# The order of flips, projection pieces and exponentials in the forgetting-attention units of a decoder layer

### What is the reference?

```python
proj = x @ w_in[l]
fq = proj[..., OFF_FQ:OFF_FK].reshape(B, S, FOX_HEADS, HEAD_DIM)   # fk, fv alike
sq = rope(proj[..., OFF_SQ:OFF_SK].reshape(B, S, SWA_HEADS, HEAD_DIM), pos)
fox_out = forgetting_attention(fq, fk, fv, ff).reshape(B, S, FOX_W)
swa_out = sliding_window_attention(sq, sk, sv, swa_sinks[l]).reshape(B, S, SWA_QW)
mix = jnp.concatenate([fox_out, swa_out], axis=-1) @ w_out[l]
...
def forgetting_attention(q, k, v, f_logit):
    c = jnp.cumsum(jax.nn.log_sigmoid(f_logit.astype(jnp.float32)), axis=1)
    ...
    for i in range(S // Q_BLOCK):
        q0, q1 = i * Q_BLOCK, (i + 1) * Q_BLOCK
        s = jnp.einsum('bqhd,bkhd->bhqk', q[:, q0:q1], k[:, :q1]) * scale
        bias = c[:, :, q0:q1, None] - c[:, :, None, :q1]
        ...
        p = jax.nn.softmax(s, axis=-1)      # causal
        outs.append(jnp.einsum('bhqk,bkhd->bqhd', p.astype(v.dtype), v[:, :q1]))
```

### What does the change do?

On TensorE the pieces behind a turn now come after the scores of the unit and before the flip, in every pair; before, they came after the flip, except in units 2, 5, 8 and 11 of the last pair (`LAST_FOX_TURNED`, where the behind piece is the first half's rotation), in which they came ahead of the scores. In unit 0 of the last pair one piece stands ahead of the turn and three behind, instead of four ahead. On VectorE, the first half of the rotation follows the copy of the flip. On ScalarE, the exponential of the next unit comes ahead of the chunk's copy, and at the end of a pair ahead of the copy of the last turned block.

```diff
-LAST_FOX_SHARES[0] = (KD // 2, 0)
+LAST_FOX_SHARES[0] = (1, KD // 2 - 1)
...
                 def attend(pair, kp, last=False):          # TensorE
                     done = 0
                     for u in range(UNITS):
-                        ahead, behind = LAST_FOX_SHARES[u] if last else FOX_SHARES[u]
-                        project(pair, kp, last, done, done + ahead)
-                        done += ahead
-                        turn(pair, u)
-                        if u >= 1:
-                            values(pair, kp, u - 1)
-                        elif past(pair):
-                            values(pair - 1, 1 - kp, UNITS - 1)
-                        if last and u in LAST_FOX_TURNED:
-                            project(pair, kp, last, done, done + behind)
-                            done += behind
-                            behind = 0
-                        if u % 2 == 0 and u + 2 < UNITS:
-                            scores(pair, kp, u + 2)
-                        elif u % 2 == 0 and not last:
-                            scores(pair + 1, 1 - kp, 0)
+                        for part, pieces in enumerate(LAST_FOX_SHARES[u] if last else FOX_SHARES[u]):
+                            if last:
+                                for piece in range(done, done + pieces):
+                                    project_swa(piece // (2 * KD + 2), piece // (2 * KD + 2) % 2,
+                                                piece % (2 * KD + 2), piece % (2 * KD + 2) + 1)
+                            else:
+                                project_fox(pair + 1, 1 - kp, done, done + pieces)
+                            done += pieces
+                            if part == 0:
+                                turn(pair, u)
+                                if u >= 1:
+                                    values(pair, kp, u - 1)
+                                elif past(pair):
+                                    values(pair - 1, 1 - kp, UNITS - 1)
+                                if u % 2 == 0 and u + 2 < UNITS:
+                                    scores(pair, kp, u + 2)
+                                elif u % 2 == 0 and not last:
+                                    scores(pair + 1, 1 - kp, 0)
                         if u >= 2 and u % 2 == 0:
                             flip_fox(pair, u)
                         elif u == 0 and past(pair):
                             flip_fox(pair - 1, UNITS)
-                        project(pair, kp, last, done, done + behind)
-                        done += behind
...
                             scale_out(pair - 1, UNITS - 1)  # VectorE
-                        if last and u in LAST_FOX_TURNED:
-                            rope(LAST_FOX_TURNED[u], 0)
                         if u >= 2 and u % 2 == 0:
                             copy_flipped(pair, kp, (u - 2) // 2)
                         elif u == 0 and past(pair):
                             copy_flipped(pair - 1, 1 - kp, TILES - 1)
+                        if last and u in LAST_FOX_TURNED:
+                            rope(LAST_FOX_TURNED[u], 0)
...
                     for u in range(UNITS):                  # ScalarE
+                        if u + 1 < UNITS:
+                            exponentials(pair, u + 1)
+                        elif not last:
+                            exponentials(pair + 1, 0)
+                        if last and u in LAST_FOX_PROJECTED:
+                            copy_raw(*LAST_FOX_PROJECTED[u])
                         if not last and u in FOX_PROJECTED:
                             copy_chunk(pair + 1, 1 - kp, FOX_PROJECTED.index(u))
-                        if u + 1 < UNITS:
-                            exponentials(pair, u + 1)
-                        if last and u in LAST_FOX_PROJECTED:
-                            copy_raw(*LAST_FOX_PROJECTED[u])
                         copy_turned(pair, u)
-                        if u + 1 == UNITS and not last:
-                            exponentials(pair + 1, 0)
```

More of the change, by code:

```diff
@@ L389, in flip_fox @@
                     flip()
[L391 to L398, removed]
                 def attend(pair, kp, last=False):
```

### What did one profiled run look like?

One profiled execution on the slowest core, in us unless ns is written; L12 is line 12 of the kernel. 1 busy time (PEld: TensorE's weight loads), 2 busy tenths in 40 slices (PEclk: granted clock), 3 DMA queues, 4 the chain that ended last, 5 costly groups with the idle time before them and its releaser, 6 DMA issues.

```text
span 2812.0 us, 47353 instructions
## 1 busy us (share of the span) xinstructions
PE 2608.9 (93%) x17459; PEld 1708.1 (61%) x17459; DVE 2269.4 (81%) x4536; ACT 920.2 (33%) x1604; POOL 1300.1 (46%) x867
## 2 busy tenths in 40 slices
PE   8999979999777745999999999999999999999996
PEld 3677646689777734665665665665664664665653
DVE  4244546668999997788888988888988989998898
ACT  3333334521135546332332332332332322332224
POOL 2110010010034441466666666666766666766762
PEclk9999979999878855999999999999999999999998
DMA  4000212320012245999999999999999999999995
GB/s 163 24 16 16 83 60 102 124 83 2 1 61 119 120 187 224 368 375 360 341 362 353 350 363 344 336 367 352 327 368 354 331 351 380 334 372 345 333 334 217
DMA packets 274155, 682.16 MB, mean 243 GB/s; under 512 B 29464, under 2 KB 111896, under 8 KB 269728
## 3 DMA queue, kind: packets, MB, share of 16 engines
q0 software_dynamic: 110592, 402.70, 38.6%
q1 hardware_dynamic: 163360, 276.73, 27.6%
HBM read 622.73 MB, written 56.62 MB: 242 GB/s over the span
## 4 chain that ended last, share of the span: by engine, by line
PE 55%; issue 8%; DVE 8%; POOL 4%; DMA 2%; ACT 1%; SPq 0%; DVEq 0%; POOLq 0%; ACTq 0%
PE o_psum L2011 27%; PE h_psum L2000 26%; POOL rt_hot L1289 3%; PE r_t_psum L1125 2%; DMA early<-u_blocks 1%; DVE wide L1853 1%; DVE rt_hot L1505 1%; DVE rt_hot L1495 1%; DVE rt_top_u L1340 1%; DVE rt_top L1338 0%; DVE rt_pos L1380 0%; POOL rt_cand L1273 0%; DVE wide L1952 0%; DMA early<-v_blocks,pick_index 0%; DVE rt_best L1378 0%
## 5 line engine op out<-in xcount | busy, mean ns | idle before, releaser
L2000 PE MATMUL h_psum<-early 128*128 128x384 bf16 (+1 forms) x6144 | 856.9, 300 | 6.9 <-DVE early L1819 4.6
L2011 PE MATMUL o_psum<-v_split,w_split 128*128 128x512 bf16 x3840 | 849.7, 379 | 2.9 <-DVE v_split L1826 1.7
L2000 PEld LDWEIGHTS h_psum<-early 128*128 128x128 bf16 x6144 | 601.5, 98 | 261.7 <-issue 8.6
L2011 PEld LDWEIGHTS o_psum<-v_split,w_split 128*128 128x128 bf16 x3840 | 375.6, 98 | 436.3 <-DVE v_split L1826 2.1
L1564 POOL DMA_INDIRECT early<-v_blocks,pick_index x320 | 466.2, 1457 | 227.1 <-DVE wide L1853 140.2
L1564 POOL DMA_INDIRECT early<-u_rows,pick_index x320 | 441.6, 1380 | 268.7 <-DVE dots L1849 195.3
L1853 DVE SCALAR_TENSOR_TENSOR wide<-early,dots,wide 128x1024 f32<-128x1024 f32 x320 | 405.5, 1280 | 24.9 <-DMA early<-v_blocks,pick_index 22.5
L1849 DVE CUSTOM_DVE_ANT_0 early<-early,wide 128x1024 f32<-128x1024 f32 x320 | 386.0, 1220 | 14.7 <-DMA early<-u_rows,pick_index 14.5
L1713 ACT ACTIVATE act_out<-h_psum 128x384 f32<-128x384 f32 (+1 forms) x256 | 97.9, 434 | 569.3 <-PE h_psum L2000 555.4
L1721 ACT ACTIVATE v_split<-early 128x512 bf16<-128x512 f32 x256 | 159.6, 624 | 338.2 <-PE o_psum L2011 328.6
L1125 PE MATMUL r_t_psum<-x_t,early 128*128 128x128 f32 (+1 forms) x1920 | 234.8, 284 | 0.0
(11 more groups left out here) (218 smaller groups left out, 2939.6 us busy)
## 6 DMA issues: line engine op xcount, KB each, us to landing
early<-u_blocks SPq DMA_DIRECT2D x128, 512.0 KB
early<-v_blocks SPq DMA_DIRECT2D x256, 256.0 KB
gates<-wide SPq DMA_DIRECT2D x20, 2048.0 KB, 6.4
gate<-gates SPq DMA_DIRECT2D x32, 1280.0 KB
early<-w_query SPq DMA_DIRECT2D x8, 1024.0 KB, 5.8
early<-w_fox SPq DMA_DIRECT2D x4, 1536.0 KB, 6.5
early<-u_rows,pick_index POOLq DMA_INDIRECT x320
early<-v_blocks,pick_index POOLq DMA_INDIRECT x320
```

Source lines behind the costliest of these rows:

```text
L2000: mm = pe.matmul(h_psum[:, half, 0:width * P], u_split[:, q % 2, part, c], xs[:, first:first + width, xpart, c, :], start=(c == 0 and part ...
L2011: mm = pe.matmul(o_psum[t][:, :], w_split[:, w_slot(r, q), part, t * P:(t + 1) * P], v_split[:, k, vpart], start=(q == 0 and part + vpart ...
```

### What were the times without the change?

| | us |
|---|---|
| median of 3 runs (lowest to highest) | 2813.83 (2813.04 to 2814.38) |
| the profiled execution's own time | 2813.83 |
| its span | 2812.0 |
| PE, DVE, ACT, POOL busy in the span | 2608.9, 2269.4, 920.2, 1300.1 |
| 110 to 310 us (200.00): PE, DVE, ACT busy | 196.75, 101.31, 79.00 |
| 310 to 412 us (102.00): PE, DVE, ACT busy | 83.18, 51.92, 33.03 |
| 325 to 412 us: PE waiting in 4 flips for scaled rows (of that, in unit 6) | 4.4 (1.12) |
| 325 to 412 us: PE waiting in 1 scores product for the bias | 3.1 |

### What did the forecast say?

TensorE was taken to set the time, with a longer VectorE and ScalarE chain added: 17 us in three pairs plus 5 us in the last, 22 us, less a little for overlap, gives 2833 us, range 2821 to 2842.

### What happened to the run time?

Run time went up by 0.78%.

The changed kernel took 2837.86 us (median of 6 runs, 2832.41 to 2838.83) against 2813.73 us of the kernel before (6 runs, 2813.04 to 2814.71): a ratio of 1.0078, 95% interval 1.0067 to 1.0089, or 24 us slower. The span of the profiled execution grew from 2812.0 to 2835.8 us. TensorE's busy time hardly moved over the whole span, from 2608.9 to 2611.6 us. But in the attention it rose, from 284.9 us (105 to 412 us before) to 290.9 us (105 to 436 us after), so of the 24 us about 18 are waiting and about 6 are slower products.

What follows compares the result with a forecast made beforehand.

Steps and rivals of the forecast that it cites:

- TensorE has no slack there: First three pairs: TensorE fills 196.75 of 200 us and waits 2.1 us for transposed probabilities, so moved flips gain almost nothing.
- The chain through VectorE and ScalarE in units 3, 5 and 7: First three pairs: later flip delays maximum, exponential and chunk copy, so pieces wait about 1.3, 1.5 and 1.6 us.
- Longer waits at the turns of units 12 and 14: First three pairs: one piece more ahead of the flips in units 10 and 12 adds about 0.7 us to each.
- The start of the last pair: The 1024-wide exponential precedes the turned copy, with one piece instead of four to cover it: about 2.3 us lost.
- The rotation in units 2 and 8 of the last pair: The rotary product stands behind the copied flip on VectorE, so the second rotation waits: about 2 us lost in each.
- The flip's hidden wait in unit 6: Last pair: the flip wait hidden in unit 6 gives back 1.1 us.
- The rival, 2807 us: ScalarE's order keeps copies from waiting, and the last pair's hidden flips and scores return 7 us; chance of faster 0.07.
- the 7 us to be had in the last pair: Last pair: hidden flips and scores would return the 7 us that the table shows, giving 2807 us; chance of faster 0.07.
- the 3 us or so that the forecast took off its 22 us for overlapping waits: Whole attention: a little taken off the 22 us sum for overlapping waits, since a stall gives later chains slack.

### Why was the prediction right, and where its sizes were off?

The direction and the main mechanism were right: 2833 us was forecast in a range of 2821 to 2842, and 2837.9 us was measured. That the number came so near is in part luck, as the sum below shows. The main cause lies in the first three pairs of heads. The later flip and ScalarE's new order hurt each other, and most of the loss needs both. In the traces these pairs lost 15.5 us with the change, 4.15 us with the flip moved alone, and 1.45 us with the exponential put ahead of the chunk's copy alone. So 9.9 us (15.5 less 4.15 less 1.45) come only from the two together. With only the chunk's copy put back ahead of the exponential the changed kernel took 2825.7 us, 12.1 us less, and these pairs lost 4.1 us.

- **TensorE has no slack there: right.** It was busy 196.75 of 200 us before and waited 2.9 us, 2.1 of them at turns. Moving the flip behind the pieces could hide almost nothing, and in these pairs it hid nothing that the trace shows.
- **The chain through VectorE and ScalarE in units 3, 5 and 7: right, but oversized.** VectorE copies the flip before it makes the next maximum, so a flip 1.3 us later makes the exponential later; and ScalarE runs in order, so the finished chunk waits for that exponential, and the next chunk's first piece waits for the PSUM bank that the chunks share. The Trainium skill's page "PSUM — Partial Sum Buffer", section "Engine vs sequencer instructions", says that the queues of ScalarE and VectorE are strict FIFO. The trace agrees: in unit 3 of the third pair ScalarE idled until its exponential could begin, although the chunk had been complete for some 0.5 us by then, and the copy began another 0.6 us later. Forecast were waits of 1.3, 1.5 and 1.6 us; measured were 1.13, 1.18 and 1.22 us. A part of this is a slip in the working: a maximum at 249.2, an exponential of 0.6 and a copy of 0.6 us end at 250.4, not near 250.6, which makes the wait in unit 3 about 1.0 us. For the longer rows the growth was charged too high: from the end of the maximum to the end of the copy ScalarE took 1.22 us in unit 3 and 1.43 us in unit 7, and the wait grew by 0.1 us between them, where 0.3 was forecast.
- **Longer waits at the turns of units 12 and 14, from the flips of units 10 and 12: right.** Forecast 0.7 us each in three pairs; with the flip moved alone the six waits rose from 2.1 to 6.1 us, 0.67 us each.
- **The start of the last pair: the wait was right, what follows it was missed.** Forecast was a wait of 2.3 us; it was 2.07 us. The term left out is the clock. In the trace of a run of 2837.6 us the granted clock fell in that wait and averaged 0.63 over the 14 us from 319 to 333 us, the lower of its two levels, 1.2 GHz, for most of the stretch, and the pair's start cost 6.84 us. In a run of 2832.7 us the same wait of 2.07 us was followed by a clock of 1.00, and the start cost 2.25 us. With four pieces ahead of the turn there was no wait and no fall in the trace, the kernel took 2831.3 us, and no run was over 2833.6. So the fall goes with the wait, but the wait alone does not settle it: of four traces with the wait three have the fall. The Trainium skill's page "TensorE: Matmul & The Clock Gate", section "What's actually happening", says of a kernel's start that the number of slow matmuls varies from run to run of the same kernel. In the middle of this kernel the cost varies too, by 4.6 us between these two traces.
- **The rotation in units 2 and 8 of the last pair: right, but oversized.** Forecast about 2 us each. With the rotation put back the kernel took 2835.0 us, 2.9 us less; by the lags of the two traces the change costs 1.8 us in unit 2 and 1.2 us in unit 8. TensorE's wait ahead of the rotation's second half is 1.31 us in unit 2, where there was none.
- **The flip's hidden wait in unit 6: right.** Forecast 1.1 us back; the lag fell by 1.29 us there. No other flip of the last pair shows a gain of more than 0.1 us beyond its own move.
- **The rival, 2807 us, in which ScalarE's order keeps the copies free of waits:** ScalarE's order alone gave 2816.6 us, not a gain, and in the changed kernel TensorE waited 11.4 us for chunk copies in the first three pairs. Of the 7 us to be had in the last pair 1.3 came back: TensorE's waits in flips fell from 4.4 to 3.1 us, and its wait of 3.1 us for the bias stayed.

By the first trace of the change the sum is 15.5 for the first three pairs, 6.84 for the start of the last, 2.9 for the rotation and 1.3 back, 23.9 us in all, and the mixing phase starts 23.94 us later (432.75 against 408.81 us). The parts add up with nothing left for overlap, so the 3 us or so that the forecast took off its 22 us for overlapping waits had no counterpart. The trace without the fall of the clock lost some 19 us: the chains, charged too high, make up the difference to 22. The fall, which the forecast lacked, adds 4.6 us. So 2833 us came near because terms that were too high, a deduction and a missing term offset one another.

What stays open is why ScalarE's order alone costs its 1.45 us in pairs 0 to 2. Its waits at turns and for the bank rose in small pieces of up to 0.6 us, about 0.5 us of lag arise at each of the two changes of pair, and no run took them apart. Open is also what decides whether the clock falls: three of four traces with the wait have the fall, and the changed kernel's runs lie between 2832.4 and 2838.8 us.

### What carries over to other kernels?

Ahead of moving work in front of a step that hands its result to another engine, follow that engine's list: here a small transposition held up VectorE's copy, that copy the next maximum, and that maximum ScalarE's exponential. On an in-order engine, put the item whose input is ready first ahead of the one whose input comes late, and price two reorderings together: neither cost more than 4.2 us in these pairs alone, and both cost 15.5. Where a long step stands at a change of phase, leave enough independent products in front of it that TensorE does not run dry: three pieces, 2 us of work, moved the median by 6.5 us here, or by 4.5 us against a second series of the changed kernel (2835.8 us).

### What did the runs show of the hardware that was not expected?

One idle time of 2.07 us on TensorE, after 200 us with a granted clock of 1.00, was followed by products at about half speed in one execution of the changed kernel (eight transposes 1.94 us, sixteen products with the values 3.51 us, eight score products 3.36 us) and at full speed in another (1.06, 1.90 and 1.77 us). Two more kernels with the same wait had the fall in their traces, and where the wait was gone the clock stayed at 1.00. Idle times of 1.31 us in the same pair had no fall behind them. Late in the pair the clock fell in all eight traces, in the kernel before too (0.50 from 394 us, behind an idle time of 3.1 us), so that fall is not the change's.
